# Two transformer blocks in fp32: the residual kept by tokens, with row norms

### What is the reference?

```
# block 1
x = x + concat(diff_attention(..), hgrn2(..)) @ w_out
x = x + (gelu(conv3(h @ w_gate)) * (h @ w_up)) @ w_down        # h = rmsnorm(x)
x = x + (p @ w_ple) * sigmoid(rmsnorm(x) @ w_ple_gate)
x = rmsnorm(x) * final_g
# block 2: h = rmsnorm(x) * g * (1 + scale) + shift, from mod = silu(c) @ ada_w + ada_b
x = x + 0.5 * gate0 * swiglu(h)
x = x + gate1 * hybrid_mixer(h)
x = x + 0.5 * gate2 * swiglu(h)
```

### What was edited?

The residual lies by tokens (`xr`: two tiles of 128 tokens x 1024). The products with `w_out`, the down weights, `w_ple`, `w_ple_gate` and the second block's `w_out` take 128 tokens as the stationary operand and 512 weight columns as the moving one. A norm sums the squares of a row with the accumulator of ScalarE's activation, in halves of 512 columns; VectorE scales the rows, TensorE turns them (`row_turn`), ScalarE applies gain and shift on the way from PSUM (`row_hi`) and VectorE forms the low part (`row_lo`). For the norm before the gate product the row's root is not applied to h but is the scale of the sigmoid. Gates are needed along the free dimension: GpSimd's queue writes the gate to memory and loads it back broadcast to all partitions (`grow`). The last two hidden pieces of a feed-forward are multiplied in an order that ends the four output quarters one after the other (`last_downs`). The fills of `psA` with products of zeros are gone.

```diff
-        xT = sb("xT", [KT, S])
+        xr = sb("xr", [TT, D])
+        gate_dram = nc.dram_tensor("gate_rows", (3, D), F32, kind="Internal").ap()
...
+HALVES = [(0, 0), (0, 1), (1, 0), (1, 1)]
...
# GpSimd
-            for m in PAIRED:
-                for k in range(0, 6, 2):
-                    pool.wait_ge(sem("sq_ready"), KT * (m - 1) + k + 2)
-                    nc.gpsimd.tensor_tensor(nb[:, k, :], nb[:, k, :], nb[:, k + 1, :], ALU.add).then_inc(sem("sq_pair"), 1)
+            for n, (at, ready) in enumerate(((16, (sem("gate_set"), 1)), (40, (sem("mod_set"), 3)), (64, (sem("gate_set"), 2)))):
+                pool.wait_ge(*ready)
+                pool.dma_start(gate_dram[n].rearrange("(k p) -> p k", p=P), modT[:, at:at + KT], allow_slow_non_contiguous=True).then_inc(sem("gate_kept"), 16)
+                pool.wait_ge(sem("gate_kept"), 16 * n + 16)
+                if n:
+                    pool.wait_ge(sem("x_ready"), (X_FFN2, X_OUT2)[n - 1] + 4)
+                pool.dma_start(grow[:, :], gate_dram[n].partition_broadcast(P)).then_inc(sem("gate_row"), 16)
...
# ScalarE
+            def row_square(m, t, c):
+                act.wait_ge(sem("x_ready"), X_ROWS[m] + 2 * t + c + 1)
...
+                a_.activation(ada_t[:, side(c)] if m == 3 else nbr[:, t, side(c)], xr[:, t, side(c)], ACT.Square,
+                              accum_out=st(sq_at + 2 * t + c)).then_inc(sem("row_square"), 1)
+                if c == 0:
+                    act.wait_ge(sem("row_square"), 4 * (m - 1) + 2 * t + 1)
+                    a_.activation(st(rb_at + t), st(sq_at + 2 * t), ACT.Identity, bias=eps, scale=1.0 / D).then_inc(sem("row_bias"), 1)
+            def row_root(m, t):
...
+                a_.activation(st(rl_at + t), st(sq_at + 2 * t + 1), ACT.Ln, bias=st(rb_at + t), scale=1.0 / D).then_inc(sem("row_log"), 1)
+                act.wait_ge(sem("row_log"), 2 * (m - 1) + t + 1)
+                a_.activation(st(rs_at + t), st(rl_at + t), ACT.Exp, scale=-0.5).then_inc(sem("row_root"), 1)
+            def row_hi(m, gain, shift):
+                for k in range(KT):
+                    act.wait_ge(sem("h_turned"), 4 * (m - 1) + k // 2 + 1)
+                    a_.activation(hh[:, k, :], h_of[m][:, k, :], ACT.Identity, bias=shift(k), scale=gain(k)).then_inc(sem("hhi_ready"), 1)
...
# VectorE
+            def x_update(x_at, n, bank, ready, gate=None):
+                t, c = HALVES[n]
+                dve.wait_ge(*ready)
+                x, y = xr[:, t, side(c)], nbr[:, t, side(c)]
+                if gate is None:
+                    v_.tensor_tensor(x, x, bank, ALU.add).then_inc(sem("x_ready"), 1)
+                    return
+                dve.wait_ge(sem("gate_row"), 16 * gate)
+                link(v_.tensor_tensor(y, bank, grow[:, side(c)], ALU.mult))
+                v_.tensor_tensor(x, x, y, ALU.add).then_inc(sem("x_ready"), 1)
...
+                        v_.tensor_scalar(nbr[:, t, side(c)], xr[:, t, side(c)], st(rs_at + t), None, ALU.mult).then_inc(sem("h_scaled"), 1)
...
+                if f == 2:
+                    modulation(4, psX[:, 0, :], 64, 72)
+                    half_gate(64)
...
# TensorE
+            def row_turn(m, t):
+                for k in range(KT):
...
+                    src = (xr if m == 2 else nbr2 if m == 3 else nbr)[:, t, P * k:P * k + P]
+                    ins = pe.transpose(h_of[m][:, k, tile_of(t)], src, ident)
+                    if t and k % 2:
+                        ins.then_inc(sem("h_turned"), 1)
...
+            def down_high(b, g, q, first):
+                t, c = HALVES[g]
+                for k in range(2):
+                    w = kview(whi[b % 3], 2)[:, k, side(c)]
+                    pe.matmul(psA[:, g, :], oh[:, q + k, tile_of(t)], w, start=(first and k == 0), stop=False, skip_group_check=True)
+                    pe.matmul(psA[:, g, :], ol[:, q + k, tile_of(t)], w, start=False, stop=False, skip_group_check=True)
...
+            def last_downs(b, f):
+                pe.wait_ge(sem("flo_ready"), FSTEP * f + FSTEP - 1)
+                have(b + 31)
+                for g in range(3):
+                    down_high(b + 31, g, 0, False)
+                    down_low(b + 31, g, 0, False)
+                have(b + 32)
+                pe.wait_ge(sem("flo_ready"), FSTEP * (f + 1))
+                for g in range(2):
+                    down_high(b + 32, g, 2, False)
+                    down_low(b + 32, g, 2, True).then_inc(sem("rows_done"), 1)
+                down_high(b + 31, 3, 0, False)
+                down_low(b + 31, 3, 0, False).then_inc(sem("wt_used"), 1)
+                for g in range(2, 4):
+                    down_high(b + 32, g, 2, False)
+                    down_low(b + 32, g, 2, True).then_inc(sem("rows_done" if g == 2 else "wt_used"), 1)
...
-                for a in range(4):
-                    pe.matmul(psA[:, a, :], zeros[:, :], zeros[:, 0:1].broadcast_to([P, 512]), start=True, stop=False, skip_group_check=True)
```

More of the change, by code:

```diff
@@ L209, in two_blocks, with sums, in2_bank, side @@
         GATE, UP = 0, 1
[L210 to L216, removed]
+        accx = psX[:, :, :].rearrange("p a (b c) -> p (a b) c", b=2)
+        nbr = nb[:, :, :].rearrange("p k s -> p (k s)").rearrange("p (t d) -> p t d", t=TT)
+        h_of = {1: accv, 2: accx, 3: accv, 4: accx, 5: accx}
+        FIRST = [(psX, 2, 3), (psX, 2, 3), (psA, 0, 1)]
+        def sums(f):
+            return (FSTEP - 1) * f
+        def in2_bank(j):
+            return psA[:, j, :] if j < 2 else psX[:, j % 3, :]
+        def side(c):
+            return slice(512 * c, 512 * c + 512)
+        def tile_of(t):
+            return slice(P * t, P * t + P)
         def cst(name, n=None):
@@ L447, in _ @@
             for j in range(4):
-                load(OUT2 + j, cols(OUT2 + j, A["w_out_2"][0], 256 * j))
+                load(OUT2 + j, square(OUT2 + j, A["w_out_2"][0], j // 2, j % 2))
             ffn(FFN3, 2, *(A[f"ffn2_{w}_2"][0] for w in ("w1", "w3", "w2")))
             o_v = out[0].rearrange("(t p) d -> p t d", p=P)
-            for g in range(4):
-                t, half = g // 2, slice(512 * (g % 2), 512 * (g % 2) + 512)
+            for g, (t, c) in enumerate(HALVES):
                 sp.wait_ge(sem("out_ready"), g + 1)
-                sp.dma_start(o_v[:, t, half], xrow[:, t, half]).then_inc(sem("stored"), 16)
+                sp.dma_start(o_v[:, t, side(c)], xr[:, t, side(c)]).then_inc(sem("stored"), 16)
             sp.wait_ge(sem("stored"), 64)
@@ L487, in hi @@
                 a_.copy(whi[b % 3][:, :], raw[b % 3][:, :]).then_inc(sem("hi_ready"), 1)
[L489 to L520, removed]
@@ L696, in _, with ffn @@
             norm_hi("da", 0)
[L697 to L708, removed]
+            hi(OUT1 + 3)
+            hi(OUT1 + 4)
+            row_square(1, 0, 0)
+            row_square(1, 0, 1)
+            row_root(1, 0)
+            row_square(1, 1, 0)
+            hi(OUT1 + 5)
+            row_square(1, 1, 1)
+            row_root(1, 1)
+            row_hi(1, lambda k: colA("norm_ffn", k), lambda k: zero)
+            def ffn(b, f):
+                fn = ACT.Gelu if f == 0 else ACT.Silu
                 def first_gate():
@@ L794, in _ @@
-            norm(3, need_pairs(X_PGATE), lambda k: modT[:, k:k + 1], None, 6)
+            a_.preload_act_table_set("natural_log_exp_and_others")
+            for t in range(TT):
+                for c in range(2):
+                    row_square(2, t, c)
+                row_root(2, t)
+                if t == 0:
+                    hi(PLE + 1)
+            row_hi(2, lambda k: colA("norm_ple", k), lambda k: zero)
+            hi(PLE + 2)
+            hi(PGATE + 2)
+            hi(PGATE + 3)
+            hi(PGATE + 4)
@@ new lines, in _, with gate_sig @@
+            act.wait_ge(sem("row_root"), 4)
+            def gate_sig(n):
+                t, c = HALVES[n]
+                act.wait_ge(*((sem("pg_rows"), n + 1) if n < 2 else (sem("wt_used"), PGATE + n + 1)))
+                if n >= 2:
+                    act.wait_ge(sem("x_ready"), X_PGATE + n - 1)
+                a_.activation(f_s[:, n % 2, :], psX[:, 2 * c + t, :], ACT.Sigmoid, scale=st(rs_at + t)).then_inc(sem("pg_sig"), 1)
+            for n in range(3):
+                gate_sig(n)
+                if n:
+                    row_square(3, 0, n - 1)
+                    gain_square(0, n - 1)
@@ L795, in _ @@
+            hi(PGATE + 5)
+            gate_sig(3)
+            a_.preload_act_table_set("natural_log_exp_and_others")
+            row_square(3, 1, 0)
+            gain_square(1, 0)
+            gain_bias(0)
+            gain_root(0)
+            row_square(3, 1, 1)
+            gain_bias(1)
+            gain_square(1, 1)
+            gain_root(1)
+            row_hi(3, lambda k: gain2[:, k:k + 1], lambda k: modT[:, k:k + 1])
+            for t in range(TT):
+                row_root(3, t)
             a_.preload_act_table(ACT.Silu)
@@ L796, in _ @@
             ffn(FFN2, 1)
```

(185 more changed lines are left out.)

503 lines of the change are left out of this document (150 added, 353 removed).

### What does the profiler show before the change?

The page is one execution under the profiler, slowest core; times in us unless marked ns, Lnnn a source line. Parts: engine busy times, 40 slices in busy tenths (PEclk is TensorE's granted clock), DMA queues, the critical chain, the costliest instruction groups (busy, mean ns, idle before and its releaser), DMA issues.

```text
span 1001.6 us, 16032 instructions
## 1 busy us (share of the span) xinstructions
PE 964.0 (96%) x6491; PEld 875.2 (87%) x6495; DVE 801.5 (80%) x1094; ACT 528.3 (53%) x655; POOL 22.8 (2%) x19
## 2 busy tenths in 40 slices
PE   6999969999999999999999999999999999999998
PEld 6999848899999999989999988988889998888886
DVE  6897984798888888799989878888975758765555
ACT  4887264554444556545444446556566464445452
POOL 1000000200000000000000000000000110000000
PEclk9999989999999999999999999999999999999999
DMA  8853321577776757479898865544433558755551
GB/s 246 250 167 126 122 84 48 174 254 272 230 264 227 270 193 252 127 261 336 290 374 284 299 223 126 185 153 126 127 127 119 169 176 281 242 190 191 186 168 42
DMA packets 146779, 199.86 MB, mean 200 GB/s; under 512 B 13232, under 2 KB 123818, under 8 KB 146730
## 3 DMA queue, kind: packets, MB, share of 16 engines
q1 hardware_dynamic: 146730, 199.20, 59.4%
HBM read 198.13 MB, written 1.05 MB: 199 GB/s over the span
## 4 chain that ended last, share of the span: by engine, by line
PE 68%; DVE 19%; ACT 4%; issue 4%; SPq 2%; DMA 1%; POOL 0%; DVEq 0%; ACTq 0%
PE psX L1819 21%; PE psX L1784 12%; DVE wlo L970 4%; PE psA L1784 4%; PE psA L1780 4%; PE psA L1779 4%; PE psX L1789 2%; PE psX L1791 2%; PE psX L1790 2%; PE psA L1796 2%; PE psA L1797 2%; PE psA L1798 2%; ACT whi L487 2%; PE psX L1847 2%; PE psX L1857 2%
## 5 line engine op out<-in xcount | busy, mean ns | idle before, releaser
L970 DVE TENSOR_TENSOR wlo<-raw,whi 128x2048 fp32r<-128x2048 f32 x151 | 345.5, 2289 | 74.6 <-ACT whi L487 74.2
L487 ACT CAST whi<-raw 128x2048 fp32r<-128x2048 f32 x150 | 286.1, 1911 | 112.1 <-PE psA L1784 64.4
L1819 PE MATMUL psX<-hboth,whi 128*128 128x512 f32 x960 | 229.1, 391 | 0.6 <-DVE scr L1376 0.6
L1819 PEld LDWEIGHTS psX<-hboth,whi 128*128 128x128 f32 x960 | 177.1, 188 | 35.6 <-DVE scr L1376 0.8
L1784 PEld LDWEIGHTS psX<-hboth,wlo 128*128 128x128 f32 x1200 | 153.0, 191 | 4.7
L1784 PE MATMUL psX<-hboth,wlo 128*128 128x256 f32 x1200 | 155.7, 283 | 0.0
L732 ACT COPY scr<-psX 128x512 f32<-128x512 f32 x60 | 35.2, 586 | 147.5 <-PE psX L1784 147.5
L1779 PE MATMUL psA<-oh,whi 128*128 128x256 f32 x320 | 77.7, 283 | 0.0
L1780 PE MATMUL psA<-ol,whi 128*128 128x256 f32 x320 | 77.7, 283 | 0.0
L1779 PEld LDWEIGHTS psA<-oh,whi 128*128 128x128 f32 x320 | 61.4, 192 | 0.0
L1780 PEld LDWEIGHTS psA<-ol,whi 128*128 128x128 f32 x320 | 61.4, 192 | 0.0
(11 more groups left out here) (378 smaller groups left out, 1745.5 us busy)
## 6 DMA issues: line engine op xcount, KB each, us to landing
raw<-in_ffn_w SPq DMA_DIRECT2D x66, 1024.0 KB, 5.4
scr<-in_ada_w SPq DMA_DIRECT2D x36, 1024.0 KB, 7.6
raw<-in_w_in SPq DMA_DIRECT2D x33, 1024.0 KB, 5.7
raw<-in_w_ffn_gate SPq DMA_DIRECT2D x11, 1024.0 KB, 5.4
raw<-in_w_ffn_up SPq DMA_DIRECT2D x11, 1024.0 KB, 5.4
raw<-in_w_ffn_down SPq DMA_DIRECT2D x11, 1024.0 KB, 4.9
raw<-in_w_out SPq DMA_DIRECT2D x8, 1024.0 KB, 5.1
raw<-in_w_ple_gate SPq DMA_DIRECT2D x4, 1024.0 KB, 5.2
```

The source lines that it names most:

```text
L487: a_.copy(whi[b % 3][:, :], raw[b % 3][:, :]).then_inc(sem("hi_ready"), 1)
L970: v_.tensor_tensor(wlo[b % 3][:, :], raw[b % 3][:, :], whi[b % 3][:, :].bitcast(F32), ALU.subtract).then_inc(sem("lo_ready"), 1)
L1819: pe.matmul(psX[:, 2 * n + t, :], kview(whi[b % 3], KT)[:, k, P * t:P * t + P], hboth[:, k, :, :].rearrange("p x s -> p (x s)"), start=(k ...
```

### How fast was the old version?

| | |
|---|---|
| median of 3 runs | 1002.81 us (1002.65 to 1003.28) |
| profiled execution | 1003.38 us |
| its span in the profile | 1001.6 us |
| granted TensorE clock, mean | 0.995 |
| TensorE products | 964.0 us busy, 96%, 6491 instructions |
| VectorE | 801.5 us, 80% |
| ScalarE | 528.3 us, 53% |
| chain that ended last | PE 68%, DVE 19%, ACT 4%, issue 4% |

### Did it help?

The kernel now needs 1.4% more time.

The changed kernel takes 1017.25 us (median of 4 runs, 1016.11 to 1018.49) against 1003.04 us before: a ratio of 1.0141, 95% interval 1.0123 to 1.0159. It is 14 us slower; 15 us faster was forecast.

The account below looks back on a forecast made before the run. The prediction took TensorE, busy for 96% of the span, to bound the kernel. 23 us removed, less 5 us added for five seams and 3 us at the end, made 15 us less: 988 us, between 977 and 999.

Parts of the forecast that it names:

- the late gate row: At the end, the gate row goes through memory twice before the last four updates can start: 3 us added.
- The wider products: Products that end in the residual: 840 of 512 columns replace 1680 of 256, 193.2 against 201.6 us, 8.4 us less.
- The sums of squares and other removed products: Products with ones counted as 5 and 3.8 us saved; products with zeros and old turnings of x, 6 us.
- longer seams: Five seams where TensorE waits for a norm, each with an added turning of rows: 5 us added in all.
- The seam before the second mixer: From the last update of x to the next product: 4.2 us before, an estimated 5.2 us after.
- The rival of the prediction: Idle seams lower TensorE's clock; half pace behind all five, some 5 us each, plus late gate row: 1010 us; slower given 0.12.

### Why was the prediction wrong?

988 us were forecast, 15 us less than before; 1017.25 us were measured, 14 us more.

The main cause of the slowdown is how the gates come to rows. They are written to memory as 1024 single values and read back broadcast to all partitions. At the end nothing can hide this: the third gate's write was issued at 995.5 us and took 8.5 us to land, the read took 4.5 us more, and the last product had ended at 1002.9 us. Without this trip the kernel fell from 1.0141 to 1.0057 of the time before (some 8.5 us; the stretch behind the last product went from 13.8 to 3.9 us, which is what it was before). The first gate's write in the second feed-forward, at 436.5 us, took 13.5 us beside the weight loads and made them late: without it too the kernel stands at 0.9998, some 6 us less. These two are the whole loss against the kernel before. That the kernel is not faster either has the further causes below.

**The end.** The prediction gave the late gate row 3 us. The mechanism was right, the term mis-sized: the end grew by 9.9 us. It had priced "goes through memory twice" without a row for a transfer of single values; the profile before shows loads of 1024 KB, which land in 5.4 us. The Trainium skill, DMA: Bandwidth & Descriptors, section "Why small descriptors are slow (HBM only)", states that every packet costs a fixed overhead and every DMA operation carries a fixed amount of descriptor metadata. By that rule a write of four-byte pieces is dear for its size. The trace shows a dear write, 4.0 KB in 8.5 us where nothing else moved against 5.3 us for a 1024 KB load, but not that this rule is the reason: the 4 KB moved between 997.0 and 997.5 us, and the write landed at 1004.0. Which part of the write costs these 6 us was not tried; no run writes the gate in another form.

**The second feed-forward.** It has no term in the prediction; from its first product to the first product of the second mixer it grew by 7.7 us, to 201.9. The change was priced on TensorE and its waits for norms alone, and the transfers of the first gate got no price. But the rate of the whole core fell to 15 to 151 GB/s while the write was under way, TensorE waited 2.1 us, and about ten products behind the wait ran at half pace, at a granted clock of 0.59. Without the first write the stretch was 198.1 us, against 204.7 us in a kernel that differs by this write and by what the read behind it reads. The read behind the write is then issued earlier, too; but the rate fell from 442 us on, and the read was issued at 450.3. That 198.1 us are still more than the 194.2 us before has to do with another wait that the prediction lacks: TensorE stands for 4.3 us ahead of the last products with the down weights, until VectorE has reduced the modulation for its fold; before, it waited 1.3 us there.

**The wider products.** The prediction took 8.4 us from 840 products of 512 columns, which replace 1680 of 256 columns (201.6 us), at the 0.23 us that the profile before showed. They ran at 0.2325 us, 840 x 0.2325 = 195.3 against 201.6 us: 6.3 us. And the products that were 512 wide already, 960 of the gate and up products, slowed from 0.228 to 0.2325 us each, 4.3 us, though their code is the same. The step that failed is that the pace of an untouched instruction was carried over. What moved it is shown: with the two new tiles (the gate row and the statistics) allotted behind all others the pace was 0.228 us again. In time this counted only without the trips, 0.9914 of the time before against 1.0006. With the trips in place it showed none (1.0137 against 1.0141): the later weights and a longer wait at the end took 3.7 us of it in the profiled execution, and 4.2 us went ahead of the first feed-forward, for which no reason is shown.

**The sums of squares and other removed products.** 14.8 us were to come from the products with ones and zeros and the old turnings, less 5 us for longer seams, the stretches in which TensorE waits for a norm. They are gone, but much of their time was time in which TensorE had nothing else to do. The third seam, from the last product of the gate to the first of the second feed-forward, held 6.2 us of such products and takes 10.8 us without them; TensorE stands idle for 6.4 us of it until the first rows are squared, rooted and scaled. The seam before the second mixer, which the prediction took as its model, went from 4.2 to 4.6 us, near the 5.2 it was given; it was no model for the third. All stretches outside the second feed-forward and the end gained together only 2.7 us, and the 3.2 us of them ahead of the first feed-forward are no more than that stretch differs between kernels (186.8 to 189.1 us in three that leave it as the change made it, 188.3 before). With the trips gone, the modulation's fold later and the tiles behind, the kernel was 8.6 us faster than before, about the 8.4 us that the wider products alone were to give. So the removed products less the longer seams came to about nothing instead of 9.8 us, an estimate by this difference.

**The rival of the prediction.** Its slower case, 1010 us, was a clock that falls in the idle seams and halves the pace behind all five for some 5 us each, with a late gate row. The granted clock did fall: 0.74 of full in 400 to 420 us and 0.91 in 600 to 620 and 800 to 820, where it was 1.00 before, and the products behind three of the five seams started 0.21 us apart, the lower of the two levels (1.2 GHz). The Trainium skill, TensorE: Matmul & The Clock Gate, section "What's actually happening", describes these two states, with the slow one as that of an idle engine; the trace agrees, 0.21 us against 0.12 for 256 columns, behind waits of 2.0 to 6.4 us. But the price is smaller: the first 32 products behind these three seams took 5.2, 5.0 and 5.2 us instead of 4.0, 3.9 and 3.9, together 3.6 us. In the six kernels that change only the trips, the fold or the tiles, the clock fell behind the third seam every time (0.60 to 0.74 in the 5 us from its first product), and behind these other two in one case of twelve; behind the first seam, where the changed kernel kept the full clock, it fell in three of the six. With the third trip and the first write gone the kernel is as fast as before, with the clock still fallen behind the third seam. So the clock is a side cost, not the cause of the slowdown; no run keeps the clock up, so what it would give back is not measured.

### What carries over to other kernels?

When a layout is turned, ask how each vector that lay along partitions comes to lie along the free dimension, and where the last one is needed: a trip through memory with single values took 13 us here, which at the end only the products still to be done could hide, and in the middle it took the rate from all other loads while it was under way. Price removed work by what the engine would do in its place: the products that filled the third seam gave nothing when they went, and the granted clock fell without them. Before new tiles are allotted between old ones, compare the pace of instructions that did not change.

### What was not expected of the hardware?

A write of 4 KB in single values, under way for 13.5 us, brought the core's rate down to 15 to 151 GB/s between 442 and 449 us, where the kernel without that write moved 340 to 420 GB/s in the same steps, one slice aside. The same kind of write at the end moved its bytes within 0.5 us and landed 6 us later.

Moving the operands in the state buffer by 4224 bytes per partition changed the pace of products with 512 moving columns from 0.228 to 0.2325 us, and that of products with 256 hardly and the other way (0.120 to 0.119 us). Which operand's place does it was not tried.
